# Squares on VectorE, weight sums on GpSimd and block-wise weight splits in a Strassen-like MLP

**Profile.** The page is one execution under the profiler, slowest core; times in us unless marked ns, Lnnn a source line. Parts: engine busy times, 40 slices in busy tenths (PEclk is TensorE's granted clock), DMA queues, the critical chain, the costliest instruction groups (busy, mean ns, idle before and its releaser), DMA issues.

```text
span 1649.0 us, 24024 instructions
## 1 busy us (share of the span) xinstructions
PE 1588.5 (96%) x9298; PEld 1267.1 (77%) x9298; DVE 1126.8 (68%) x1709; ACT 798.9 (48%) x1230; POOL 221.6 (13%) x206
## 2 busy tenths in 40 slices
PE   6999989999999999999999999999999999999999
PEld 3777767878787877667667887878888887878787
DVE  5555544595959597788686758577685467686868
ACT  5555544644445456424554545353463372626353
POOL 0234340000000000233310501305031000000000
PEclk7999999999999999999999999999999999999999
DMA  4212212514141512222203223121220351414131
GB/s 148 77 55 74 78 39 77 192 55 150 45 160 40 158 33 71 66 73 79 66 1 103 53 65 82 49 77 40 80 74 14 97 197 64 141 64 141 65 102 51
DMA packets 197856, 135.85 MB, mean 82 GB/s; under 512 B 10667, under 2 KB 185276, under 8 KB 197748
## 3 DMA queue, kind: packets, MB, share of 16 engines
q1 hardware_dynamic: 197748, 134.36, 27.2%
HBM read 132.16 MB, written 2.18 MB: 81 GB/s over the span
## 4 chain that ended last, share of the span: by engine, by line
PE 74%; DVE 12%; issue 7%; ACT 4%; POOL 1%; DMA 1%; SPq 0%; POOLq 0%; ACTq 0%; DVEq 0%; PEldq 0%
PE bank L241 11%; PE bank L243 11%; PE bank L242 11%; PE bank L997 5%; PE bank L998 5%; PE bank L999 5%; PE bank L505 4%; PE bank L2006 4%; PE bank L507 3%; PE bank L506 3%; DVE arena L2310 2%; DVE w_lo L225 2%; ACT w_hi L221 1%; PE bank L1831 1%; PE bank L1560 1%
## 5 line engine op out<-in xcount | busy, mean ns | idle before, releaser
L225 DVE TENSOR_TENSOR w_lo<-raw,w_hi 128x1024 fp32r<-128x1024 f32 x154 | 192.7, 1252 | 98.1 <-ACT w_hi L221 97.4
L241 PE MATMUL bank<-m_hi,w_hi 128*128 128x512 f32 x592 | 234.4, 396 | 4.3 <-POOL w_lo L231 2.8
L243 PE MATMUL bank<-m_hi,w_lo 128*128 128x512 f32 x592 | 231.4, 391 | 0.0
L242 PE MATMUL bank<-m_lo,w_hi 128*128 128x512 f32 x592 | 231.1, 390 | 0.0
L221 ACT CAST w_hi<-raw 128x1024 fp32r<-128x1024 f32 x170 | 177.3, 1043 | 89.3 <-PE bank L243 56.0
L1029 ACT CAST d_hi<-arena 128x1024 fp32r<-128x1024 f32 x112 | 117.4, 1050 | 135.5 <-PE bank L999 98.5
L241 PE MATMUL bank<-h_hi,w_hi 128*128 128x512 f32 x368 | 147.8, 402 | 10.1 <-DVE h_lo L376 5.5
L1034 DVE TENSOR_TENSOR d_lo<-arena,d_hi 128x1024 fp32r<-128x1024 f32 x112 | 135.5, 1216 | 18.6 <-ACT d_hi L1029 18.6
L242 PE MATMUL bank<-h_lo,w_hi 128*128 128x512 f32 x368 | 145.4, 395 | 0.0
L243 PE MATMUL bank<-h_hi,w_lo 128*128 128x512 f32 x368 | 145.2, 395 | 0.0
L241 PEld LDWEIGHTS bank<-m_hi,w_hi 128*128 128x128 f32 x592 | 111.6, 188 | 30.6 <-POOL w_lo L231 3.2
(11 more groups left out here) (327 smaller groups left out, 3328.2 us busy)
## 6 DMA issues: line engine op xcount, KB each, us to landing
raw<-in_w_in SPq DMA_DIRECT2D x64, 512.0 KB, 3.8
raw<-in_l_w_ff SPq DMA_DIRECT2D x32, 512.0 KB, 4.1
arena<-in_l_w_ff SPq DMA_DIRECT2D x32, 512.0 KB, 5.7
raw<-in_w_mlp_up SPq DMA_DIRECT2D x32, 512.0 KB, 4.1
arena<-in_w_mlp_down SPq DMA_DIRECT2D x32, 512.0 KB, 5.5
raw<-in_l_w_in SPq DMA_DIRECT2D x24, 512.0 KB, 3.8
raw<-in_l_w_out SPq DMA_DIRECT2D x8, 512.0 KB, 4.2
arena<-gb_rows SPq DMA_DIRECT2D x16, 256.0 KB, 4.7
```

Of the source, the lines that this page charges most:

```text
L225: dve.tensor_tensor(w_lo[q.par][:], raw[q.par][:], w_hi[q.par][:].bitcast(F32), ALU.subtract).then_inc(s["w_ready"], 1)
L241: pe.matmul(g_bank[q.par][:], w_hi[q.par][:, k], hi[:, k], start=(k == 0), stop=False)
L242: pe.matmul(g_bank[q.par][:], w_hi[q.par][:, k], lo[:, k], start=False, stop=False)
L243: last = pe.matmul(g_bank[q.par][:], w_lo[q.par][:, k], hi[:, k], start=False, stop=(k == KT - 1))
```

**Starting point.**

- median of 3 runs: 1650.02 us (1646.58 to 1650.90)
- profiled execution: 1650.90 us, span 1649.0 us
- PE busy: 1588.5 us, 96% of the span
- DVE busy: 1126.8 us, 68%
- ACT busy: 798.9 us, 48%
- POOL busy: 221.6 us, 13%
- 1400 to 1649 us, within the second MLP: PE 244.75, DVE 179.50, ACT 115.54, POOL 0.00 us of 249.00; granted clock 1.00

**Computes.**

```python
D_MODEL, SEQ, D_FF = 1024, 512, 4096
def sqrelu_mlp(h, w1, w2):
    return jnp.square(jax.nn.relu(h @ w1)) @ w2
...
x = x + sqrelu_mlp(rms_norm(x, norm_ffn), w1, w2)                         # layer 0
...
x = x + jnp.square(jax.nn.relu(h2 @ w_mlp_up)) @ w_mlp_down               # layer 1
```

**Change tried.** The square of the relu moves from ScalarE (`ACT.Square`) to VectorE (a product of the tile with itself). The four pairs of sums of weight blocks move from VectorE to GpSimd, in a queue of their own, `pool_mlp`. The casts and subtractions that split the down weights work on one block of 512 columns at a time instead of two, and TensorE waits for each block by itself. The first three halves of a group are split after up panels 5, 6 and 7 instead of 4, 5 and 6. The counts of the semaphore `w2_lo` double accordingly.

```diff
--- before.py
+++ after.py
@@ -943,9 +943,9 @@
                 return lay_mid[i][part][:].rearrange("p k (j c) -> p (k j) c", c=HALF)[:, QT * u + c0:QT * u + c1]
             return (e_hi, e_lo)[part][:, 3 * u + c0 - S1:3 * u + c1 - S1]
 
-        def w2_half(h):
+        def w2_block(h, u):
             row, col = W2_AT[h // 2]
-            return w2_raw[:, row + 2 * (h % 2):row + 2 * (h % 2) + 2, col * SEQ:(col + 1) * SEQ]
+            return w2_raw[:, row + u, col * SEQ:(col + 1) * SEQ]
 
         def up_panel(base, g, j):
             return Panel(base, KT, g, j)
@@ -961,7 +961,7 @@
                 if g == 0:
                     sp.wait_ge(s["phase_done"], 8 * (i + 1))
                 else:
-                    sp.wait_ge(s["w2_lo"], HALVES * n - 1 + hf)
+                    sp.wait_ge(s["w2_lo"], 2 * HALVES * n - 2 + 2 * hf)
                 for k in ks:
                     sp.dma_start(w2_raw[:, k, :], w2g[:, KT * g + k, :]).then_inc(w2_in[hf], 16)
 
@@ -984,12 +984,13 @@
             m = HALVES * n + h
             c, pr, new = PRODUCTS[p]
             pe.wait_ge(s["hid_lo"], 3 * (QT * n + 2 * hf + 1) + LO_AT[c])
-            pe.wait_ge(s["w2_lo"], m + 1)
             for a in range(2):
                 if hf == 0 and NS * n + BANK_READ[p][a] > 0:
                     pe.wait_ge(s["sum_r"], NS * n + BANK_READ[p][a])
                 for v in range(2):
                     u = 2 * hf + v
+                    if a == 0:
+                        pe.wait_ge(s["w2_lo"], 2 * m + v + 1)
                     first, end = hf == 0 and v == 0, hf == 1 and v == 1
                     tok = slice(a * P, (a + 1) * P)
                     left, left_lo = combos(i, 0, u, c, c + 1)[:, 0, tok], combos(i, 1, u, c, c + 1)[:, 0, tok]
@@ -1026,30 +1027,15 @@
                 act.wait_ge(w2_in[hf], 16 * 4 * (n + 1))
             if m >= 3:
                 act.wait_ge(s["half_done"], m - 2)
-            act.copy(d_hi[m % 3][:], w2_half(h)).then_inc(s["w2_hi"], 1)
+            for v in range(2):
+                act.copy(d_hi[m % 3][:, v], w2_block(h, 2 * hf + v)).then_inc(s["w2_hi"], 1)
 
         def dve_w2_low(dve, n, h):
             m = HALVES * n + h
-            dve.wait_ge(s["w2_hi"], m + 1)
-            dve.tensor_tensor(d_lo[m % 3][:], w2_half(h), d_hi[m % 3][:].bitcast(F32), ALU.subtract).then_inc(s["w2_lo"], 1)
-
-        def dve_w2_sum(dve, n, k, hf):
-
-            def block(row, col):
-                return w2_raw[:, row + 2 * hf:row + 2 * hf + 2, col * SEQ:(col + 1) * SEQ]
-
-            b11, b12, b21, b22 = block(0, 0), block(0, 1), block(QT, 0), block(QT, 1)
-            if k == 0:
-                dve.wait_ge(w2_in[hf], 16 * 4 * (n + 1))
-                dve.wait_ge(s["w2_lo"], HALVES * n + hf + 1)
-            elif k == 1:
-                dve.wait_ge(s["w2_t"], 8 * n + hf + 1)
-            elif k == 2:
-                dve.wait_ge(s["w2_lo"], HALVES * n + 4 + hf + 1)
-            else:
-                dve.wait_ge(s["w2_t"], 8 * n + 4 + hf + 1)
-            o, left, right = ((b11, b12, b11), (b12, b22, b12), (b11, b22, b11), (b21, b21, b11))[k]
-            dve.tensor_tensor(o, left, right, ALU.subtract).then_inc(s["w2_t"], 1)
+            for v in range(2):
+                dve.wait_ge(s["w2_hi"], 2 * m + v + 1)
+                dve.tensor_tensor(d_lo[m % 3][:, v], w2_block(h, 2 * (h % 2) + v), d_hi[m % 3][:, v].bitcast(F32),
+                                  ALU.subtract).then_inc(s["w2_lo"], 1)
 
         def act_mlp(act, base, i):
             for g in range(GROUPS):
@@ -1065,8 +1051,6 @@
                         act.wait_ge(s["hid_lo"], 3 * z)
                     act.activation(pair[:, 3 * e:3 * e + 2], g_bank[q.par][:].rearrange("p (j c) -> p j c", j=2),
                                    ACT.Relu).then_inc(bank_free[q.par], 1)
-                    act.wait_ge(bank_free[q.par], q.k + 2)
-                    act.activation(pair[:, 3 * e:3 * e + 2], pair[:, 3 * e:3 * e + 2], ACT.Square).then_inc(s["hid_sq"], 1)
                     if g == 0 and j == 0:
                         act_tokens(act, i, KT - 1)
                     if not (i == 1 and g == GROUPS - 1 and j >= KT - 2):
@@ -1081,8 +1065,8 @@
                         act.copy(combos(i, 0, u, S1, S4 + 1), pair[:, 5:8]).then_inc(s["hid_hi"], 1)
                     if g == 0 and j in (2, 3):
                         act_token_squares(act, i, j - 2)
-                    if 4 <= j < 7:
-                        act_w2_high(act, n, j - 4)
+                    if j >= 5:
+                        act_w2_high(act, n, j - 5)
                 for h in range(3, HALVES):
                     act_w2_high(act, n, h)
                     if i == 0 and g == GROUPS - 1:
@@ -1122,6 +1106,9 @@
                     z = QT * n + u
                     if g == 0 and j == 0:
                         dve_split(dve, q.next())
+                    dve.wait_ge(bank_free[q.par], q.k + 2)
+                    dve.tensor_tensor(pair[:, 3 * e:3 * e + 2], pair[:, 3 * e:3 * e + 2], pair[:, 3 * e:3 * e + 2],
+                                      ALU.mult).then_inc(s["hid_sq"], 1)
                     dve.wait_ge(s["hid_sq"], 2 * z + e + 1)
                     if e == 0:
                         dve.tensor_tensor(pair[:, 2], pair[:, 1], pair[:, 0], ALU.subtract).then_inc(s["hid_s"], 1)
@@ -1140,24 +1127,16 @@
                         low(i, u, S1, S4 + 1, 5, 3 * z + 3)
                     if g == 0 and j == 4:
                         dve_token_root(dve, i)
-                    if 4 <= j < 7:
-                        dve_w2_low(dve, n, j - 4)
-                    if 5 <= j < 7:
-                        dve_w2_sum(dve, n, 0, j - 5)
+                    if j >= 5:
+                        dve_w2_low(dve, n, j - 5)
                 if g == 0:
                     dve.wait_ge(s["tok_r"], 3 * (i + 1))
                     dve.wait_ge(s["xt_sb"], KT * (i + 1))
-                for hf in range(2):
-                    dve_w2_sum(dve, n, 1, hf)
                 for h in range(1, HALVES):
                     if h % 2 == 0:
                         add(n, h // 2 - 1, 1)
                     if 3 <= h + 2 < HALVES:
                         dve_w2_low(dve, n, h + 2)
-                    if h in (2, 3):
-                        dve_w2_sum(dve, n, 2, h - 2)
-                    if h in (5, 6):
-                        dve_w2_sum(dve, n, 3, h - 5)
                     if h % 2 == 1 and h < HALVES - 1:
                         add(n, h // 2, 0)
                     if i == 0 and g == GROUPS - 1:
@@ -1167,6 +1146,28 @@
                     add(n, NP - 1, 1)
             if i == 0:
                 dve_back(dve, lambda a: add(GROUPS - 1, NP - 1, a))
+
+        def pool_mlp(pool, i):
+            for g in range(GROUPS):
+                n = GROUPS * i + g
+
+                def block(row, col, hf):
+                    return w2_raw[:, row + 2 * hf:row + 2 * hf + 2, col * SEQ:(col + 1) * SEQ]
+
+                for hf in range(2):
+                    pool.wait_ge(w2_in[hf], 16 * 4 * (n + 1))
+                    pool.wait_ge(s["w2_lo"], 2 * (HALVES * n + hf) + 2)
+                    pool.tensor_tensor(block(0, 0, hf), block(0, 1, hf), block(0, 0, hf), ALU.subtract).then_inc(s["w2_t"], 1)
+                for hf in range(2):
+                    pool.wait_ge(s["w2_t"], 8 * n + hf + 1)
+                    pool.tensor_tensor(block(0, 1, hf), block(QT, 1, hf), block(0, 1, hf), ALU.subtract).then_inc(s["w2_t"], 1)
+                for hf in range(2):
+                    pool.wait_ge(s["w2_lo"], 2 * (HALVES * n + 4 + hf) + 2)
+                    pool.tensor_tensor(block(0, 0, hf), block(QT, 1, hf), block(0, 0, hf), ALU.subtract).then_inc(s["w2_t"], 1)
+                for hf in range(2):
+                    pool.wait_ge(s["w2_t"], 8 * n + 4 + hf + 1)
+                    pool.tensor_tensor(block(QT, 0, hf), block(QT, 0, hf), block(0, 0, hf), ALU.subtract).then_inc(s["w2_t"], 1)
+
 
 
         QUADS = ((2, 0), (3, 0), (2, 1), (3, 1), (0, 1), (1, 1), (0, 0), (1, 0))
@@ -1202,7 +1203,7 @@
             if 2 <= k < 6:
                 dve.wait_ge(s["f_sq"], 2 * k - 2)
             if k == 6:
-                dve.wait_ge(s["w2_lo"], HALVES * GROUPS)
+                dve.wait_ge(s["w2_lo"], 2 * HALVES * GROUPS)
             dve.tensor_tensor(quad_room(k, 1), xt[:, tt, j * SEQ:(j + 1) * SEQ], g_rep[:, j * SEQ:(j + 1) * SEQ],
                               ALU.mult).then_inc(s["f_g"], 1)
 
@@ -2611,11 +2612,13 @@
             fence(pool, 1)
             pool_gla(pool)
             fence(pool, 2)
+            pool_mlp(pool, 0)
             pool_in1(pool)
             pool_att(pool)
             fence(pool, 3)
             pool_gdn(pool)
             fence(pool, 4)
+            pool_mlp(pool, 1)
 
 
 NAMES = ["x", "l0_norm_mix", "l0_w_in", "l0_w_gk_up", "l0_b_gk", "l0_g_onorm", "l0_w_out", "l0_norm_ffn",
```

**Effect.** New time over old: 1.0469, so slower.

The changed kernel takes 1727.87 us (median of 4, 1726.03 to 1728.57) against 1650.46 us (4 runs of before): ratio 1.0469, 95% interval 1.0445 to 1.0492. It is 77 us slower.

The account below looks back on a forecast made before the run. The prediction took TensorE's own matmuls to set the pace of both MLPs. Its terms, -4.8 us for the crowded start and +2.8 us for the later split, gave -2 us: likeliest 1648 us, range 1641 to 1655.

Parts of the forecast that it names:

- TensorE sets the pace: In both MLPs TensorE's own matmuls set the pace; its only wait from a busy VectorE is 3.5 us for low parts.
- VectorE loses 78 us of sums and gains 44 us of squares: Over eight groups, block subtractions of 1.22 us leave VectorE, 78 us, and squares of about 0.68 us come, 44 us.
- A sum costs GpSimd about 2.4 us: Each weight-block subtraction moved to GpSimd takes about 2.4 us, judged by its weight subtraction of the same size.
- The crowded start: Half products 2 to 5 of each group lose 0.6 us to crowding; the change gives this back, 4.8 us in all.
- the later place: Half 2's weights are split one panel later, so TensorE newly waits 0.35 us per group, 2.8 us in all.
- None of this is on the path: The work moved between engines, 78 us off VectorE and 44 us onto it, does not by itself delay TensorE.
- the sums on GpSimd fit: GpSimd's sum for half 6 runs about 1533.8 to 1536.2, before TensorE comes to that half near 1540.
- The strongest way to slower: GpSimd and VectorE slow each other while streaming; TensorE waits 1.2 us more per group, 1658 us; chance of slower 0.15.
- The quarter: The slowdown assumed for VectorE beside GpSimd: a quarter slower over the 5 us ahead of half product 2.

**Why the prediction was wrong.**

**The main cause.** The weight sums on GpSimd stop VectorE. While a GpSimd sum (2.4 to 2.85 us in the mean of each of the four, two SBUF inputs) runs, a VectorE instruction with both inputs in SBUF that starts behind it stands until it is over: a sum of 256 columns took up to 2.52 us instead of 0.425. In each group of 1024 hidden units one such sum in up panel 6 and three in a row in the last panel (7.42 us instead of 1.27) fall into GpSimd's sums. So the weights of the third of the down product's 14 half products come late, and TensorE stands 7.6 us and then runs at half clock for a while. Waits of TensorE for the low parts of the down weights (weight minus its cast, made on VectorE) rose from 3.5 to 64.4 us; its idle time by 57.6 us and its busy time by 20.7 us, together the loss. With GpSimd kept just as long at the same places by fills, which read nothing, the kernel took 1646.7 us, beside 1650.5 before and 1727.9 changed.

The Trainium skill, "SBUF — State Buffer", section "SBUF: two separate sides", describes this as a lock: a VectorE instruction with two SBUF inputs and a GpSimd instruction that reads SBUF want one pair of ports, and whichever starts first has it "for the whole instruction". By that rule, the trace agrees: holds end with the GpSimd instruction (a sum of 256 columns 0.3 us behind it), GpSimd's first sum is held in its turn (2.72 us), and the fills hold nothing (no small sum over 427 ns).

**Step by step.**

- *TensorE sets the pace, and in the kernel before waits only 3.5 us for the low parts.* Right. That also bounds what any relief of VectorE can give.
- *VectorE loses 78 us of sums and gains 44 us of squares.* Right as work: the squares took 44.1 us, and with fills VectorE was busy 20.3 us less than before (the split into blocks, which the forecast left out, costs 143.0 - 135.5 = 7.5 us more). Wrong as time: in the changed kernel it was busy 91 us more.
- *A sum costs GpSimd about 2.4 us.* Near: 2.40 to 2.85 us in the mean of the four, the excess being its own stands.
- *The crowded start gives back 4.8 us and the later place costs 2.8 us, so 2 us faster.* The first term holds, the second was too small. In the kernel with fills, which holds nothing, the third to sixth half products of a group took 11.1 to 11.3 us instead of 11.9 to 12.0 in seven of the eight groups, 0.7 us or more given back where 0.6 was forecast; but the first two took 6.26 us instead of 5.5 to 5.6, so the later place cost 0.7 us a group and not 0.35, and the two nearly cancel. That this kernel took 3.8 us less than the one before rests on one run and lies within the spread of the kernel before (1646.6 to 1654.6 us).
- *None of this is on the path; the sums on GpSimd fit.* This is the step that failed. It placed the sums against the time at which TensorE needs them, which is right (ScalarE's casts waited 3.4 us for GpSimd's sums, and 37.0 us for VectorE's before), and took the two engines as independent: the forecast sum has no term for what GpSimd's sums do to VectorE. The runs show 32 small sums and 32 subtractions for the down weights held by GpSimd, for 114 us in all, and 77 us more for the kernel.
- *The strongest way to slower: the engines slow each other by a quarter, 1.2 us per group, 1658 us.* The right pair of engines, with the wrong mechanism and size: TensorE waited about 7.6 us per group. The quarter came from no row. A stand is not a rate: an instruction of 0.42 us pays the whole 2.5 us, and three that follow each other pay three times. And it left out TensorE's clock, with which another 20.7 us went.

**The rows that held it.** The trace of the kernel before had the effect in another stage, where GpSimd and VectorE run together. VectorE's weight subtraction, both inputs in SBUF, with its maximum far above its median:

```profile
L225 DVE TENSOR_TENSOR w_lo<-raw,w_hi x154: 1207/1224/1680, 17.5 to 1598.4; 128x1024 fp32r<-128x1024 f32 x154
```

and its timeline there (x2 stands for two instructions of 1.27 us):

```profile
1039.03 2.50 POOL L2524 TENSOR_TENSOR arena<-arena,masks 128x512 f32<-128x512 f32 x2
1039.49 0.69 DVE L2450 TENSOR_TENSOR arena<-arena,bank 128x512 f32<-128x512 f32 x1 [1.69 <-PE bank L2006]
1041.02 1.58 DVE L225 TENSOR_TENSOR w_lo<-raw,w_hi 128x1024 fp32r<-128x1024 f32 x1
```

The subtraction that reads a PSUM bank keeps its 0.69 us under GpSimd's work; the one that reads SBUF twice, begun with 0.5 us of GpSimd's instruction left, takes 1.58 instead of 1.22 us. The hold was small there, as it met the last 0.5 us of an instruction of 1.27 us. Which stage, how long GpSimd's instruction is and how many of VectorE's follow it had to be asked, not the mean.

**The parts of the loss.** They do not add up, as each run changes what the others meet. With the sums back on VectorE 59 of 77 us went; with the squares back on ScalarE 9; with the splits back at their earlier place 13; with sums cut into four pieces 26; and the sums moved alone cost 42 us over the kernel before. The place matters through what GpSimd's sums meet: at the earlier place the small sums of the last panel are at 425 ns, but squares and longer subtractions are held instead, so VectorE's busy time fell by 6.5 us only and TensorE's one long wait became several of at most 3.5 us.

What is open: how the 20.7 us of slower clock would shrink with shorter stands. With the splits at their earlier place, where TensorE's waits for low parts in the down products were at most 3.5 us, its busy time was just as high (1611.4 us); with the sums back on VectorE, where they were at most 1.7 us, the granted clock stayed at 1.00 in all eight down products. Why VectorE got only one instruction through each of three GpSimd sums in a row is not shown either.

**What to carry to other kernels.**

Before work goes to GpSimd because VectorE is loaded, look at which of VectorE's instructions beside it have both inputs in SBUF, and count each of them at the length of GpSimd's instruction, above all short ones that wait for one another. Cutting GpSimd's work into short pieces gave back a third of the loss here, and moving it earlier less. Look in the trace for a stage in which both already run, and read the maximum and not the mean: it shows the hold. Work without SBUF reads (fills) was free on GpSimd here, and VectorE work with one input in PSUM ran beside GpSimd's sums undisturbed (at most 752 ns, 743 in the mean before); long sums of two SBUF tensors were worth leaving on VectorE, 1.22 us each.

**What the runs showed of the hardware.**

- The hold lasts until GpSimd's instruction ends: up to 2.52 us for 0.42 us of work with 1024-column sums, 0.85 us with 256-column ones. Behind that end a held instruction of 256 columns takes 0.28 us more, one of 512 columns 0.55 and one of 1024 columns 1.08 (alone they take 0.42, 0.69 and 1.22 us). In the kernel before, too, the weight subtractions of 1024 columns that started beside a GpSimd instruction in other stages ended 1.08 us behind its end.
- The one that starts first is not held. In the changed kernel 16 squares started 0.22 to 0.26 us ahead of a GpSimd sum: they took 678 to 686 ns as ever, and that sum 2.68 to 2.73 us instead of 2.40. With the splits at their earlier place eight squares started behind a GpSimd sum and took 1.75 to 2.72 us, and the sum 2.40.
- Behind three GpSimd instructions in a row VectorE got one instruction through each, not all at the first gap.
- VectorE's instructions with one input in PSUM (the adds, 741 ns in the mean) did not change: 743 ns before, with no GpSimd beside them; 16 of them ran beside a GpSimd sum and took 732 to 752 ns.
- A fill of 1024 columns on GpSimd took 0.96 us, a sum of two such tensors 2.4 us.
